# First projections on raw x as it arrives, first-pass weights in later x's space, and mixing order read from tables

## What was changed

In the first pass, x chunks are multiplied by the norm's gain as each lands (`raw` on VectorE) and TensorE makes three of the projections of each tile at once (A's gate and value of channel group 0, B's channel group 1); the inverse root of the tokens is multiplied in afterwards (`raw_out`). Nine of the `w_in` weights of pass 0 get a home in the part of `H` that belongs to the x of segment 1; so do pass 0's pooling buffers, and that x is loaded during the first MLP. Weights of `out` and later wait on GpSimd until pass 0's last pooling window is made. The `DG` weights are built in six pieces in place of three. Each shuffle is split into a way out and a way in. The newest tap of C's convolution moves from VectorE to ScalarE, and the taps and `V` have more buffers; ScalarE copies the layer norm's mean out of PSUM. The gate's product is written to PSUM in place of the ring of four buffers. The order of all the small steps of mixing comes from three tables, one for pass 0, one for passes 1 and 3, one for pass 2; `PARTS` splits steps into their parts on each engine so that a table can place each of them (the diff shows a part of the first table).

```diff
+HOMES.update({("w_in", 0, i): 5 + len(LATE) + i - 8 for i in range(8, 17)})
...
+MIX_STEPS = {
+    0: """
+    raw0a sq'0a sq'1a sq'2a sq'3a sq'4a sq'5a sq'6a diag0 diag1 rx0a rx1a rx2a rx3a rx4a rx5a rx6a sq'7a rx7a rx0b rx1b
+    sq'0b sq'1b raw1a ss'0a sq'2b raw2a raw3a root'7a raw4a ss'1a ss'2a ss'3a raw5a ss'4a ss'5a ss'6a ss'7a ss'0b ss'1b
+    raw6a ss'2b raw7a rx2b rx3b rx4b raw0b ss'3b raw1b raw2b ss'4b raw3b raw4b sq'3b sq'4b rx5b rawout0a xn'0a xn'1a rx6b
+    xn'2a rx7b xn'3a xn'4a rawglu0a xn'5a rawsg0a sq'5b sq'6b sq'7b raw5b ss'5b ss'6b ss'7b root'7b raw6b raw7b xn'6a
+    xn'7a xn'0b rawsg0b sg1a xn'1b xn'2b rawout0b a1a us0a sg2a sg1b xn'3b xn'4b xn'5b rawglu0b xn'6b xn'7b a2a u0a a1b
+    diag2 glu1a glu2a glu1b diag3 a2b glu2b gx0a diag4 sg2b cc0a cc0b diag5 yq0 gx0b yq1 yq2 win1 yadd0 yadd1 c0a conv0
+    conv1 c0b u0b conv2 ysq0 ysq1 ysq2 ysq3 us0b cc1a ysq4 ysq5 yadd2 keep0 yq3 yadd3 wm1 yadd4 yq4 tap.phases0 yq5 gx1a
...
+def mix_order(n):
+
+
+    out = []
+    for word in MIX_STEPS[0 if n == 0 else 2 - n % 2].split():
+        end = word[-1] if word[-1] in "abc" else ""
+        head = word[:-1] if end else word
+        name = head.rstrip("0123456789")
+        m, before = int(head[len(name):]), name.endswith("'")
+        what, _, kind = name.rstrip("'").partition(".")
+        if before and what in ("sq", "acc", "ss", "root", "xn"):
+            kind = "nx" if n == 0 else "ple"
+        k = n - 1 if before else n
+        tiles = tiles_of(k) if k >= 0 else SEG_TILES[0]
+        out.append((what, kind, k, m, tiles["abc".index(end)] if end else None))
     return out
...
+        for i in range(9):
+            at = 1024 + i % 2 * 512
+            self.WS[NSLOT + 5 + len(LATE) + i] = self.H[:, i // 2, at:at + 512].bitcast(BF16).rearrange("p (k n) -> p k n", k=8)
...
+        def raw(c, t):
+
+            groups = [(("ag", 0, 0, t.idx), ("sg", 0, 0, t.idx), weight("w_in", 0, 3)),
+                      (("av", 0, 0, t.idx), ("glu", 0, 0, t.idx), weight("w_in", 0, 0)),
+                      (("u", 0, 1, t.idx), ("us1", t.idx), weight("w_in", 0, 7))]
+            for key, freed_by, i in groups if c == 0 else []:
+                open_[key] = bank(key, freed_by)
+            pe.wait_ge("raw_v", c, t.idx)
+            for key, freed_by, i in groups:
+                ins = nc.tensor.matmul(open_[key][:, 0:t.w], self.WS[self.wslot[i]][:, c, :], self.N[:, c, t.lo:t.lo + t.w],
+                                       start=(c == 0), stop=(c == 7))
+                if c == 7:
+                    ins.then_inc(*M.inc("mm", *key))
+                    used(i, key)
+
...
+        def newest_tap(n, l, j):
+
+            if j == 1:
+                act.wait_ge(*(("pld", 0, 0) if n == 0 else ("mm", "pg", n - 1, 7, tiles_of(n - 1)[-1].idx)))
+            elif j == 2:
+                act.wait_ge("mix_c", n, 0, tiles_of(n)[-1].idx)
+            elif n == 0:
+                act.wait_ge("n", "nx", -1, 7, SEG_TILES[0][1].idx)
+                act.wait_ge("us1", SEG_TILES[0][1].idx)
+            else:
+                act.wait_ge("n", "ple", n - 1, 7, tiles_of(n - 1)[-1].idx)
+            act.wait_ge("v", n, j, tiles_of(n)[-1].idx)
+            nc.scalar.activation(self.taps(n, j).rearrange("p (s m) -> p s m", s=8), self.V[n, j][:, 2:10, :], AF.Copy,
+                                 scale=self.col(P_CCW + l * 9 + 6 + j)).then_inc(*M.inc("tap_a", n, j))
...
+                nc.scalar.activation(self.MEAN, psum("ln_s", n)[:, 0:128], AF.Copy).then_inc(*M.inc("mean", n))
...
+        def raw(c, t):
+
+            dve.wait_ge("x_in%d_%d" % (c, t.idx))
+            nc.vector.tensor_scalar(self.N[:, c, t.lo:t.lo + t.w], self.H[:, c, t.h0:t.h0 + t.w], self.gain("nx", -1, c), None,
+                                    op0=ALU.mult).then_inc(*M.inc("raw_v", c, t.idx))
+
+        def raw_out(t):
+
+            r = self.root("nx", -1, t)
+            dve.wait_ge("rs", "nx", -1, t.idx)
+            ag, av, u = (psum(key, 0, m, t.idx)[:, 0:t.w] for key, m in (("ag", 0), ("av", 0), ("u", 1)))
+            nc.vector.tensor_tensor(ag, ag, r, op=ALU.mult).then_inc(*M.inc("ags", t.idx))
+            nc.vector.tensor_tensor(av, av, r, op=ALU.mult).then_inc(*M.inc("avs", t.idx))
+            nc.vector.tensor_tensor(self.U[0, 1][:, t.ph:t.ph + t.np, 2:130], u.rearrange("p (s m) -> p s m", s=t.np),
+                                    r.rearrange("p (s m) -> p s m", s=t.np), op=ALU.mult).then_inc(*M.inc("us1", t.idx))
...
-            mean = psum("ln_s", n)[:, 0:128]
-            nc.vector.tensor_tensor(y, y, mean.unsqueeze(1).broadcast_to([128, 8, 128]), op=ALU.subtract).then_inc(*M.inc("xm", n, j))
+            dve.wait_ge("mean", n)
+            nc.vector.tensor_tensor(y, y, self.MEAN.unsqueeze(1).broadcast_to([128, 8, 128]), op=ALU.subtract).then_inc(*M.inc("xm", n, j))
...
-            chained(nc.vector.tensor_copy(self.V[:, 0:2, 1:128], self.V[:, 8:10, 0:127]))
-            acc = self.RS[:, 0:1024].rearrange("p (s m) -> p s m", s=8)
-            chained(nc.vector.tensor_scalar(acc, self.V[:, 2:10, :], w2, None, op0=ALU.mult))
-            chained(nc.vector.scalar_tensor_tensor(acc, self.V[:, 1:9, :], w1, acc, op0=ALU.mult, op1=ALU.add))
...
+        def older_tap(n, l, seg, j, k):
+
+            w = self.col(P_CCW + l * 9 + k * 3 + j)
+            if k == 1:
+                dve.wait_ge("vs", n, j)
+                dve.wait_ge("tap_a", n, j)
+            else:
+                dve.wait_ge("tap", n, j, 1)
+            if seg == 1:
+                s = self.SMX[j]
                 dve.wait_ge("scc_in", n)
-                chained(nc.vector.tensor_scalar(s, v2, w2, None, op0=ALU.mult))
-                chained(nc.vector.scalar_tensor_tensor(s, v1, w1, s, op0=ALU.mult, op1=ALU.add))
-                chained(nc.vector.scalar_tensor_tensor(s, v0, w0, s, op0=ALU.mult, op1=ALU.add))
+                nc.vector.scalar_tensor_tensor(s, self.SCC[:, j, :, k], w, s, op0=ALU.mult, op1=ALU.add)
+            acc = self.taps(n, j).rearrange("p (s m) -> p s m", s=8)
+            nc.vector.scalar_tensor_tensor(acc, self.V[n, j][:, k:k + 8, :], w, acc, op0=ALU.mult, op1=ALU.add
...
+        for i in first[:12]:
+            if i == 3:
+                pool.wait_ge("x_in3_1")
             load(i)
         nc.gpsimd.dma_start(out=self.PW[:], in_=self.pw).then_inc(*M.dma("pw_in"))
+        held, begun = first[12:], False
...
+                if (n, m) == (0, 0):
+                    begun = True
+                    for i in held:
+                        load(i)
...
+                if (n, m) == (0, 2):
+                    for i in [i for i in held if self.worder[i][0] == "w_in"]:
+                        load(i)
+                        held.remove(i)
...
+        def shuffle_out(n, j):
...
+        def load_taps(j):
+            nc.sync.dma_start(out=self.WT[:, j * 320:j * 320 + 320], in_=self.wt[0][:, j * 320:j * 320 + 320]
+                              ).then_inc(*M.dma("wt_in%d" % j if j else "wt_in", 0))
+
+        load_x(SEG_TILES[0][0], range(2))
+        nc.sync.dma_start(out=self.MSK[:], in_=self.msk).then_inc(*M.dma("msk_in"))
+        load_taps(0)
+        load_x(SEG_TILES[0][0], range(2, 8))
+        load_taps(1)
+        load_x(SEG_TILES[0][1])
         nc.sync.dma_start(out=self.BKF[:], in_=self.blk).then_inc(*M.dma("blk_in"))
-        nc.sync.dma_start(out=self.MSK[:], in_=self.msk).then_inc(*M.dma("blk_in"))
-        nc.sync.dma_start(out=self.WT, in_=self.wt[0]).then_inc(*M.dma("wt_in", 0))
-        load_x(SEG_TILES[0][0])
-        load_x(SEG_TILES[0][1])
+        load_taps(2)
         for n, (l, seg) in enumerate(PASSES):
...
+            shuffle_out(n, 0)
+            shuffle_in(n, 0)
+            shuffle_out(n, 1)
+            shuffle_out(n, 2)
+            shuffle_in(n, 1)
+            shuffle_in(n, 2)
...
+            for k, (t, c) in enumerate([(t, c) for t in SEG_TILES[1] for c in range(8)] if n == 0 else []):
+                sp.wait_ge("mm", "up", 0, k // 3, SEG_TILES[0][-1].idx)
+                load_x(t, [c])
```

More of the change, by code:

```diff
@@ L137, in mlp_line @@
     return line
[L140 to L208, removed]
@@ L236, in tail_line, with with_parts @@
     return out + waiting
+PARTS = {"a": ("sg", "glu"), "u": ("us",), "c": ("cc", "gx"), "conv": ("yq", "ysq", "yadd"), "pool": ("mixb",),
+         "stat": ("var",), "stat_s": ("cent_s",)}
+def with_parts(steps):
+    placed, out = set(steps), []
+    for step in steps:
+        if step[0] == "raw" and ("rx",) + step[1:] not in placed:
+            out.append(("rx",) + step[1:])
+        out.append(step)
+        if step[0] == "tap" and step[1] == "newest" and ("tap", "phases") + step[2:] not in placed:
+            out.append(("tap", "phases") + step[2:])
+        out += [part for part in ((what,) + step[1:] for what in PARTS.get(step[0], ())) if part not in placed]
+    return out
 def schedule():
@@ L242, in schedule @@
     for n in range(LAST + 1):
-        out += mix_line(n, held)
```

(92 more changed lines are left out.)

183 lines of the change are left out of this document (116 added, 67 removed).

## The computation

```python
def trunk_layer(h, p_i, st_a, st_p, st_c, pos0, ...):
    n = rms_norm(h, g_mix)
    z = n @ w_in                                        # 1024 -> 2176
    a_v, a_g, u_b, c_b, c_c, c_x = split(z)             # 384, 384, 256, 384, 384, 384
    ge = concatenate([st_a, a_v * sigmoid(a_g)])        # A: GLU
    ya = causal_depthwise_conv(ge, conv_a_w) + conv_a_b #    width 31
    out_a = silu(layer_norm(ya, ln_a_g, ln_a_b))
    pooled = trailing means of u_b over 2/4/8/16 positions, minus the token
    out_b = grouped_map(pooled, pool_w) * pool_scale    # B
    ve = concatenate([st_c, c_c * c_x])
    out_c = c_b * causal_depthwise_conv(ve, conv_c_w)   # C: width 3
    h = h + concatenate([out_a, out_b, out_c]) @ w_out
    h = h + square(relu(rms_norm(h, g_mlp) @ w_up)) @ w_down      # 1024 -> 4096 -> 1024
    h = h + sigmoid(rms_norm(h, g_ple) @ w_ple_gate) * (p_i @ w_ple_proj)
    return h, new states of A, B and C
# y = rms_norm(h) after two layers
```

## Where the time went without the edit

| | us |
|---|---|
| median of 3 runs | 1556.12 (1553.09 to 1557.93) |
| the profiled execution, and its span on the slowest core | 1560.42, 1559.4 |
| PE matmul busy | 1465.5 (94%) |
| DVE / ACT / POOL busy | 781.0 / 573.7 / 528.9 |
| mean granted TensorE clock, by core | 0.983 to 0.988 |

### Its profile

One profiled execution on the slowest core, in us unless ns is written; L12 is line 12 of the kernel. 1 busy time (PEld: TensorE's weight loads), 2 busy tenths in 40 slices (PEclk: granted clock), 3 DMA queues, 4 the chain that ended last, 5 costly groups with the idle time before them and its releaser, 6 DMA issues.

```text
span 1559.4 us, 25580 instructions; the slowest of 8 cores (1547.3 to 1559.4 us)
## 1 busy us (share of the span) xinstructions
PE 1465.5 (94%) x8599; PEld 828.5 (53%) x8668; DVE 781.0 (50%) x1318; ACT 573.7 (37%) x1120; POOL 528.9 (34%) x719
## 2 busy tenths in 40 slices
PE   4699999999997999999989899999999899999995
PEld 1254444445564666666556344444456566666653
DVE  6364543423856447522386554342195744433376
ACT  3255553002234754311325555310223575421145
POOL 1425241234320635132522334223452063313405
PEclk9899999999998999999999999999999999999998
DMA  8587554544835455434564655544574545655813
GB/s 183 88 179 139 79 78 68 79 73 73 138 55 96 67 84 76 72 63 76 95 112 63 143 83 80 75 62 81 88 124 62 91 66 85 90 82 107 156 42 110
DMA packets 115422, 142.76 MB, mean 92 GB/s; under 512 B 50560, under 2 KB 57376, under 8 KB 115232
## 3 DMA queue, kind: packets, MB, share of 16 engines
q0 software_dynamic: 58256, 106.08, 45.5%
q1 hardware_dynamic: 57040, 35.04, 8.4%
HBM read 232.13 MB, written 16.95 MB: 160 GB/s over the span
## 4 chain that ended last, share of the span: by engine, by line
PE 82%; DVE 7%; DMA 5%; issue 3%; ACT 2%; SPq 0%; DVEq 0%; POOL 0%; ACTq 0%; POOLq 0%
PE pb L552 47%; PE pb L706 28%; PE pb L565 4%; DMA gd<-R 2%; PE pb L611 1%; DMA WS<-w_in 1%; DMA R<-yd 1%; DMA H<-xt 1%; DVE RS L1087 1%; DVE RS L1088 1%; DVE R L1200 1%; DVE H L921 1%; DVE N L921 1%; PE pb L624 0%; DVE R L1009 0%
## 5 line engine op out<-in xcount | busy, mean ns | idle before, releaser
L552 PE MATMUL pb<-N,WS 128*128 128x384 bf16 (+2 forms) x3727 | 665.2, 339 | 13.7 <-DVE R L1101 6.3
L552 PEld LDWEIGHTS pb<-N,WS 128*128 128x128 bf16 x3760 | 368.9, 98 | 302.3 <-issue 21.6
L706 PE MATMUL pb<-R,WS 128*128 128x512 bf16 (+2 forms) x2444 | 432.7, 339 | 1.1
L706 PEld LDWEIGHTS pb<-R,WS 128*128 128x128 bf16 x2464 | 240.9, 98 | 191.9 <-issue 1.0
L1185 DVE TENSOR_SCALAR pb<-pb 128x512 f32<-128x512 f32 (+2 forms) x320 | 187.3, 595 | 234.1 <-PE pb L552 213.0
L801 ACT ACTIVATE SQ<-H 128x512 bf16<-128x512 f32 (+2 forms) x250 | 134.4, 540 | 356.6 <-DVE H L1195 327.4
L897 ACT ACTIVATE R<-pb 128x512 bf16<-128x512 f32 (+2 forms) x320 | 162.4, 514 | 235.3 <-DVE pb L1185 234.8
L1194 DVE TENSOR_TENSOR pb<-pb,RS 128x512 f32<-128x512 f32 (+2 forms) x80 | 47.7, 596 | 287.8 <-PE pb L706 287.8
L1294 POOL TENSOR_TENSOR R<-R,SQ 128x384 f32<-128x384 f32 (+4 forms) x130 | 132.8, 1029 | 151.1 <-ACT SQ L801 148.8
L552 PE MATMUL pb<-R,WS 128*128 128x512 bf16 (+2 forms) x886 | 167.4, 340 | 1.2 <-issue 0.2
L552 PEld LDWEIGHTS pb<-R,WS 128*128 128x128 bf16 x896 | 87.5, 98 | 72.9 <-issue 1.7
(11 more groups left out here) (149 smaller groups left out, 1138.3 us busy)
## 6 DMA issues: line engine op xcount, KB each, us to landing
WS<-w_up POOLq DMA_DIRECT2D x128, 256.0 KB, 3.9
WS<-w_down POOLq DMA_DIRECT2D x124, 256.0 KB, 4.6
WS<-w_in POOLq DMA_DIRECT2D x68, 256.0 KB, 5.1
WS<-w_out POOLq DMA_DIRECT2D x32, 256.0 KB, 5.3
WS<-w_pg POOLq DMA_DIRECT2D x24, 256.0 KB, 7.0
H<-xt SPq DMA_DIRECT2D x16, 256.0 KB, 13.1
yt<-H SPq DMA_DIRECT2D x16, 256.0 KB, 4.1
gd<-R SPq DMA_DIRECT2D x12, 256.0 KB, 5.9
```

The source lines that it names most:

```text
L552: ins = nc.tensor.matmul(pb[:, 0:cols], self.WS[self.wslot[i]][:, k0 + k, :], rhs(k), start=(at == 0), stop=(at == len(order) - 1))
L706: ins = nc.tensor.matmul(pb[:, 0:t.w], self.WS[self.wslot[i]][:, k, :], self.HID[:, kq * 8 + k, t.lo:t.lo + t.w], start=(kq == 0 and k == ...
```

## Timing with the edit

Change in run time: -2.5%.

The changed kernel takes 1515.27 us (median of 4 runs, 1513.83 to 1521.52) against 1556.12 us before; the ratio is 0.9748 with a 95% interval of 0.9709 to 0.9787, so 41 us or 2.5% are gone. Its profiled execution took 1513.83 us. In some executions, whatever the kernel (a fourth one of the kernel before, 1603.96 us, and all of experiment 1), some cores were granted less clock than the others, and such executions, or in experiments 1 and 4 such cores, are left out of what is compared here.

The account below looks back on a forecast made before the run. TensorE, busy 94% of the span, was taken to bound the kernel, with only its idle time in mixing to be won. The sum was 1556 - 21 (first pass) - 8 (later passes) = 1527 us, range 1514 to 1542.

Parts of the forecast that it names:

- the first pass was put at 21 us: First pass: of 36 us TensorE idle and about 3 us of lost clock, 21 us would be won.
- Later passes put at 8 us: Mixing in later passes: a tap moved to ScalarE and finer order win a third to a half of losses, 8 us.
- Raw x put at 8 us: Start of first pass: 24 raw matmuls follow each tile's chunks and fill the wait for loads, 8 us won.
- "VectorE had room, so I subtract nothing": Before 60 us: VectorE gains about 14 us of raw scaling and rooting where it had room, so nothing is subtracted.
- The shuffles put at 11 us, and 2 us of clock: First pass, third shuffle beside the later x's load: 11 of 13.4 us idle and 2 of 3 us clock won.
- The end "untouched": End of the kernel: the change leaves it untouched, so no gain was counted there.
- The way it could have ended slower: All four passes: rigid tables make engines wait out of turn, held `out` weights arrive late; about 1568 us; slower 0.04.

Follow-up runs that it names:

- experiment 1: The changed kernel with the mixing steps of passes 1, 2 and 3 in the order of the kernel before: 1576.65 us, median of five runs.
- experiments 1 and 4: Besides experiment 1, the changed kernel with no weight load held back on GpSimd in pass 0: 1519.03 and 1519.47 us in the two runs that count.

## Looking back

### Why the prediction was right, and where its steps were not

The forecast was 1527 us, 29 less than before, in a range of 1514 to 1542; measured were 1515.27 us, 41 less. The direction and the range held, the range by 1.3 us at its low end, and one of the four runs (1513.83 us) lies below it. The steps did not hold as well as that: the first pass was put at 21 us and gave 14.1, the later ones at 8 and gave 25.6, the end at nothing and gave 2.9. That the sum came near is in part luck, as one error covered part of the other.

**The main cause.** Most of the gain is the new order of the mixing steps in passes 1 to 3, read from tables, together with an instruction moved off VectorE: the newest tap of C's convolution, which ScalarE now makes. Four kernels show it, with the three mixing stages in us: old order and all three taps on VectorE (the kernel before) 260.6, 256.7, 260.6; old order, newest tap on ScalarE and the other new parts (more buffers, the gate's product in PSUM) 266.6, 257.1, 266.1; tables and the other new parts, with the tap on VectorE 255.3, 248.1, 256.2; all of it 252.6, 247.1, 252.6. The tables without the tap's move keep 18.3 of 25.6 us; the new parts without the tables lose 11.9. Of the 25.6 us the gate's product in PSUM accounts for 2.9. What the old order does with the other new parts and the tap on VectorE was not run, so how much of the loss of 11.9 us comes from the tap alone stays open; in that run VectorE waited 4.1 us for ScalarE's tap, and TensorE then 7.7 us for VectorE. What the order does is seen in TensorE's waits in pass 1 on one core: 8.8 us before, 3.0 after. The convolution's matmuls now stand among the gate's, so the layer norm can run on VectorE and ScalarE while TensorE still has work.

**Later passes put at 8 us.** The mechanism (gaps that end on small VectorE steps and on a shuffle back, closed by a moved tap and a finer order) was right; the term was mis-sized. The prediction took a third to a half of the waits. In pass 1 two thirds of them went, and with them went the falls of the clock: on core 0 before, TensorE was granted 1.2 GHz for 3.4 us in pass 1, 3.4 in pass 2 and twice 3.4 in pass 3, each time after waits of 1.1 to 3.2 us; after, no core fell from 2.4 GHz in these passes. The mean granted clock of the profiled core in the stretch ahead of and around `out` of pass 1 rose from 0.92 to 1.00. The Trainium skill, "TensorE: Matmul & The Clock Gate", section "What's actually happening", puts it that the throttled state is the default and that activity releases it. The trace agrees so far as these falls all came behind waits and went away with them.

**Raw x put at 8 us.** Wrong. Raw x stands for the projections that start on x as it arrives, ahead of its norm. With them taken out, and the head of the first pass's table written anew for that, the kernel took 1514.03 us and the first stage 250.4 in place of 249.4 us. The step said that the raw matmuls follow the chunks and fill the wait for the loads. But six of the eight chunks of the first tile are there only between 16 and 20.5 us, and the table had VectorE build two pieces of the convolution's weights until 20.1 us first: the first raw matmul starts at 20.6 us, where the normalised one had started at 24.3. In the changed kernel TensorE does nothing at all until then, because the raw matmuls stand at the head of its list and the sums of squares behind them; ScalarE waits 7.6 us for TensorE in turn.

**"VectorE had room, so I subtract nothing".** Wrong as well. Raw x costs 10.8 us of VectorE between 20 and 60 us (on one core 32.5 busy with it, 21.7 without), on the engine whose normalised x the next projections need.

**The shuffles put at 11 us, and 2 us of clock.** A shuffle is the way of the GLU's output through DRAM into another layout. That TensorE's idle time there was a wait for the shuffles was right: 13.4 us of it on the profiled core, all gone. Which transfer it was, and why it was slow, were wrong. The third shuffle was said to be slow beside the load of the later x, which in fact was issued at 79.2 us, after that transfer had landed at 78.6; and TensorE's longest wait there, 10.0 us, was for the second shuffle's way back. Beside both ran loads of input weights. The gain comes from keeping these loads away from the shuffles, by homes for these weights, loaded early, and by holding back the loads behind them: with these loads let go again the first stage took 256.3 us, 6.9 more, and TensorE waited 6.0 us for the first shuffle. New waits of 4.2 us for VectorE and 2.6 for GpSimd took part of the gain back, and of the clock less was won than said: 0.73 rose to 0.93 between 60 and 85 us, but 0.86 stood in the 25 us behind, where it had been 1.00. With 1 us for raw x this leaves 6.2 of the first pass's 14.1 us to its order, the taps and the moved load together; they were not told apart, except that putting the newest tap back on VectorE cost this stage 2.3.

**The end "untouched".** Wrong, 2.9 us. Writing the gate's product to PSUM frees a buffer one step sooner; with the product back in SBUF the end went from 58.8 to 61.8 us and the kernel to 1519.54 us.

**The way it could have ended slower**, rigid tables that make engines wait out of turn, came true with these tables only at the start, as told of raw x, and cost nothing against the kernel before: TensorE idles 23.1 us of the first 60, before 22.8. It is what the old lists did with the new parts (273.6 us for the first stage without raw x, where the table takes 250.4). The 1568 us given for it were worked out from no measured row.

### What to carry to other kernels

When every engine walks one list, moving an instruction to a freer engine and giving it its own place in that engine's order are one change: the move and the other new parts cost 12 us here in three passes in the old order, and won 26 with the new one. Before a start-up wait is put to use, read when the chunks land one by one, and what the consuming engine must do first. And look at the issue times before a slow transfer is blamed on a neighbour: the neighbour must have been in flight, and the transfer must be the one that the matmuls waited for.

### What the runs showed of the hardware

- Sixteen loads of 256 KB each, issued by SyncE from 1.5 to 16.7 us with weights loading beside them, took 12.4 us in the median to land, and the first of them 3.2. Without raw x, chunks 0 and 1 of x were in use at 5.9 and 10.3 us, the six others of the tile, issued by 8.4 us, from 16.1 to 20.5.
- A transfer of 256 KB in runs of 256 bytes took 2.6 us to land on a quiet machine, and 14.6 us passed before its landing was acted on with weight loads from another engine's queue beside it.
- A short wait of TensorE can cost more than its length: a wait of 3.35 us near the end of the kernel before was followed by eight 272-column matmuls in 1.97 us, which take 1.09 us at full clock. A wait of 2.45 us at the same place in the changed kernel was followed by eight of them in 1.09 us.
